# One opening stage for a two-block transformer kernel: loads and first norm joined

## The diff under test

The two first stages become one. The tokens get a semaphore for each tile, so the sum of squares of a tile waits for that tile alone. Behind the tokens come only the identity part of the tables (64 KB) and the first norm's gain rows, which are turned by themselves; then the two weight blocks; then the small loads, the rest of the tables and the rotary table. ScalarE takes a one-element square root before its first tile. All five tiles have their own buffer for the scaled rows, where there were two; the turned tiles go through four PSUM banks, where there were eight. The gain columns and lambda are worked out behind the norm.

```diff
+            for t, (t0, n) in enumerate(TILES1[1:], 1):
+                sp.dma_start(h[0:n, t, :], x[t0 - META:t0 - META + n, :]).then_inc(tokens[t], 16)
+            sp.dma_start(m.masks[:, 0:P], dram["masks"][:, 0:P]).then_inc(s["first"], 16)
+            sp.dma_start(mix_rows[:], dram["mix_norm_g"][0].rearrange("(k p) -> k p", p=P)).then_inc(s["first"], 16)
+            m.send_blocks(sp, 2)
+            sp.wait_ge(s["cleared"], 1)
             ...small loads, now counted by s["small"]
-            sp.dma_start(turns[:], dram["turns"]).then_inc(m.turns_loaded, 16)
-            m.send_blocks(sp, 2)
-            sp.wait_ge(m.tokens_loaded, 16 * (1 + len(TILES1)))
-            sp.wait_ge(m.turns_loaded, 16)
+            sp.dma_start(m.masks[:, P:], dram["masks"][:, P:]).then_inc(s["small"], 16)
+            sp.dma_start(turns[:], dram["turns"]).then_inc(turns_loaded, 16)
+            sp.wait_ge(turns_loaded, 16)

+        def _(act):
+            act.wait_ge(s["cleared"], 1)
+            nc.scalar.activation(ss[:, 1, 0:1], m.eps[:], ACT.Sqrt)
+            for i, t in enumerate(range(1, nt, 2)):
+                act.wait_ge(tokens[t], came[t])
+                nc.scalar.activation(junk[0:n, 1, :], h[0:n, t, :], ACT.Square, scale=D ** -0.5,
+                                     accum_out=ss[0:n, 0, t:t + 1]).then_inc(s["act_squared"], 1)
+            act.wait_ge(s["squared"], -(-nt // 2))
+            nc.scalar.activation(ss[:, 1, :], ss[:, 0, :], ACT.Sqrt, bias=m.eps[:, 0:1]).then_inc(s["root"], 1)
+            act.wait_ge(s["inverse"], 1)
+            for t, (_, n) in enumerate(TILES1):
+                nc.scalar.activation(normed[0:n, t, :], h[0:n, t, :], ACT.Copy,
+                                     scale=ss[0:n, 2, t:t + 1]).then_inc(s["normed"], 1)
+            act.wait_ge(sums, 2)
+            nc.scalar.activation(ls[:, 2:4], ls[:, 0:2], ACT.Exp).then_inc(exps, 1)

+        def _(dve):
+            for i, t in enumerate(range(0, nt, 2)):
+                dve.wait_ge(tokens[t], came[t])
+                nc.vector.tensor_tensor_reduce(... accum_out=ss[0:n, 0, t:t + 1]).then_inc(s["squared"], 1)
+            ...reciprocal, mix_cols from PSUM, the ten evictions
+            dve.wait_ge(s["small"], 16 * n_small)
+            ...two lambda sums, the copy of all gain columns, lambda
-        setup_stage(m, h, turns, work, names)
-        m.close()
-        norm_stage(m, "n1", rows_of(h, TILES1, [(hn, "mix_g")]), m.arena + work)
+        opening_stage(m, h, hn, turns, names, 20480 + feat)
         m.close()
```

More of the change, by code:

```diff
@@ L622, in multiply, with opening_stage @@
         return ins
-def setup_stage(m, h, turns, rows, names):
+def opening_stage(m, h, hn, turns, names, at):
     nc, ps, dram = m.nc, m.ps, m.dram
[L628 to L634, removed]
+    nt = len(TILES1)
+    normed = m.area("n1_normed", [P, nt, D], at)
+    at += 4 * nt * D
+    junk = m.area("n1_junk", [P, 2, D], at)
+    at += 8 * D
+    stage = m.area("gain_rows", [P, 2, P], at)
+    lq = m.area("lambda_rows", [P, 4, 64], at + 1024)
+    lw = m.area("lambda_work", [P, 2, 64], at + 2048)
+    ls = m.area("lambda_sums", [P, 4], at + 2560)
+    mix_rows = m.area("mix_rows", [KD, P], at + 2592)
+    mix_cols = m.area("mix_cols", [P, KD], at + 3104)
+    ss = m.area("n1_ss", [P, 3, nt], at + 3136)
+    s = {name: m.sem("n1_" + name) for name in
+         "cleared first small mix_turned mix_taken squared act_squared root inverse normed turned evicted".split()}
+    gains_turned = m.sem("gains_turned")
     sums = m.sem("lambda_sums_ready")
     exps = m.sem("lambda_exps_ready")
-    m.tokens_loaded = m.sem("tokens_loaded")
-    m.turns_loaded = m.sem("turns_loaded")
-    at, m.col_of, loads = 0, {}, []
+    turns_loaded = m.sem("turns_loaded")
+    tokens = [m.sem(f"tokens{t}_loaded") for t in range(nt)]
+    came = [32] + [16] * (nt - 1)
+    to, m.col_of, loads = 0, {}, []
     for name, src in names:
         k = src.shape[0]
[L642 to L647, removed]
+        if to < P and to + k > P:
+            to = P
+        m.col_of[name] = to
+        loads.append((src, to // P, to % P, k))
+        to += k
+    assert to <= 2 * P
     n_small = 1 + len(loads) + 4 + 2 + 2
@@ L653, in _ @@
             x = dram["x"][0]
-            sp.dma_start(h[0:META, 0, :], dram["meta_tokens"]).then_inc(m.tokens_loaded, 16)
-            sp.dma_start(h[META:P, 0, :], x[0:P - META, :]).then_inc(m.tokens_loaded, 16)
+            sp.dma_start(h[0:META, 0, :], dram["meta_tokens"]).then_inc(tokens[0], 16)
+            sp.dma_start(h[META:P, 0, :], x[0:P - META, :]).then_inc(tokens[0], 16)
             for t, (t0, n) in enumerate(TILES1[1:], 1):
-                sp.dma_start(h[0:n, t, :], x[t0 - META:t0 - META + n, :]).then_inc(m.tokens_loaded, 16)
@@ L662, in _ @@
+            m.send_blocks(sp, 2)
+            sp.wait_ge(s["cleared"], 1)
+            for src, g, to, k in loads:
+                sp.dma_start(stage[to:to + k, g, :], src).then_inc(s["small"], 16)
             for i, name in enumerate(("lambda_q1", "lambda_k1", "lambda_q2", "lambda_k2")):
-                sp.dma_start(lq[:, i, :], dram[name].to_broadcast([P, 64])).then_inc(small, 16)
+                sp.dma_start(lq[:, i, :], dram[name].to_broadcast([P, 64])).then_inc(s["small"], 16)
             for i, src in enumerate((dram["b_q_gain_2"], dram["k_gain_2"].unsqueeze(0))):
-                sp.dma_start(m.gpe[:, i, :], src[:, NOPE:].to_broadcast([P, ROPE])).then_inc(small, 16)
+                sp.dma_start(m.gpe[:, i, :], src[:, NOPE:].to_broadcast([P, ROPE])).then_inc(s["small"], 16)
@@ L666, in _ @@
             for i, name in enumerate(("a_ig_bias_2", "a_fg_bias_2")):
                 sp.dma_start(m.gate_bias[:, MH * i:MH * (i + 1)],
-                             dram[name].to_broadcast([P, MH])).then_inc(small, 16)
-            sp.dma_start(turns[:], dram["turns"]).then_inc(m.turns_loaded, 16)
-            m.send_blocks(sp, 2)
-            sp.wait_ge(m.tokens_loaded, 16 * (1 + len(TILES1)))
-            sp.wait_ge(m.turns_loaded, 16)
+                             dram[name].to_broadcast([P, MH])).then_inc(s["small"], 16)
@@ L674, in _ @@
+            sp.dma_start(m.masks[:, P:], dram["masks"][:, P:]).then_inc(s["small"], 16)
+            sp.dma_start(turns[:], dram["turns"]).then_inc(turns_loaded, 16)
+            sp.wait_ge(turns_loaded, 16)
         @block.tensor
         def _(pe):
-            pe.wait_ge(small, 16 * n_small)
-            for g in range(2):
-                ins = pe.transpose(ps[:, g, 0:P], stage[:, g, :], m.ident)
-            ins.then_inc(turned, 1)
+            pe.wait_ge(s["first"], 32)
+            pe.transpose(ps[:, 4, 0:KD], mix_rows[:], m.ident[0:KD, 0:KD]).then_inc(s["mix_turned"], 1)
@@ new lines, in _ @@
+            u = 0
+            for t, (_, n) in enumerate(TILES1):
+                pe.wait_ge(s["normed"], t + 1)
+                for half in range(2):
+                    if u >= 4:
+                        pe.wait_ge(s["evicted"], u - 3)
+                    for k in range(4):
+                        f = 4 * half + k
+                        ins = pe.transpose(ps[:, u % 4, k * P:k * P + n], normed[0:n, t, f * P:(f + 1) * P],
+                                           m.ident[0:n, 0:n])
+                    ins.then_inc(s["turned"], 1)
+                    u += 1
@@ new lines, in _ @@
+            pe.wait_ge(s["small"], 16 * n_small)
+            for g in range(2):
+                ins = pe.transpose(ps[:, 5, g * P:(g + 1) * P], stage[:, g, :], m.ident)
+            ins.then_inc(gains_turned, 1)
+        @block.scalar
+        def _(act):
+            act.wait_ge(s["cleared"], 1)
+            nc.scalar.activation(ss[:, 1, 0:1], m.eps[:], ACT.Sqrt)
+            for i, t in enumerate(range(1, nt, 2)):
+                n = TILES1[t][1]
+                act.wait_ge(tokens[t], came[t])
+                nc.scalar.activation(junk[0:n, 1, :], h[0:n, t, :], ACT.Square, scale=D ** -0.5,
+                                     accum_out=ss[0:n, 0, t:t + 1]).then_inc(s["act_squared"], 1)
+                act.wait_ge(s["act_squared"], i + 1)
+            act.wait_ge(s["squared"], -(-nt // 2))
+            nc.scalar.activation(ss[:, 1, :], ss[:, 0, :], ACT.Sqrt, bias=m.eps[:, 0:1]).then_inc(s["root"], 1)
+            act.wait_ge(s["inverse"], 1)
+            for t, (_, n) in enumerate(TILES1):
+                nc.scalar.activation(normed[0:n, t, :], h[0:n, t, :], ACT.Copy,
+                                     scale=ss[0:n, 2, t:t + 1]).then_inc(s["normed"], 1)
+            act.wait_ge(sums, 2)
+            nc.scalar.activation(ls[:, 2:4], ls[:, 0:2], ACT.Exp).then_inc(exps, 1)
@@ L683, in _ @@
             step = m.dve_steps.on(dve)
-            nc.vector.memset(stage[:], 0.0).then_inc(cleared, 1)
             nc.vector.memset(m.eps[:], EPS)
-            dve.wait_ge(small, 16 * n_small)
+            nc.vector.memset(ss[:], 1.0)
+            nc.vector.memset(stage[:], 0.0).then_inc(s["cleared"], 1)
```

(29 more changed lines are left out.)

## The computation

```python
meta = jnp.broadcast_to(meta_tokens.astype(x.dtype)[None], (B, N_META, D_MODEL))
h = jnp.concatenate([meta, x], axis=1)            # (1, 528, 1024)
...
xf = h.astype(jnp.float32)
y = xf * lax.rsqrt(jnp.mean(xf * xf, axis=-1, keepdims=True) + NORM_EPS)
hn = (y * g.astype(jnp.float32)).astype(h.dtype)
proj = jnp.einsum('bld,dp->blp', hn, w_in[l])     # 1024 -> 3072
lam = jnp.exp(sum(lq1 * lk1)) - jnp.exp(sum(lq2 * lk2)) + lam_init
```

## The kernel as it stood

| what | before |
| --- | --- |
| median of 3 runs | 2412.07 us (2405.59 to 2413.85) |
| the profiled execution: its time, its span | 2414.9 us, 2413.0 us |
| TensorE, VectorE, ScalarE busy over the span | 93%, 71%, 58% |
| 0 to 17 us: TensorE busy, DMA share | 0.00 us, 0.58 |
| 17 to 20 us: TensorE busy, DMA share | 0.69 us, 0.99 |
| 20 to 34 us: TensorE busy, DMA share | 6.64 us, 0.30 |
| 34 to 60 us: TensorE busy, DMA share | 24.15 us, 0.20 |
| 60 to 129 us: TensorE busy, DMA share | 69.00 us, 0.23 |
| granted TensorE clock, 0 to 129 us and 129 to 300 us | 1.00 and 0.93 of full speed |

### Its profile

One profiled execution on the slowest core, in us unless ns is written; L12 is line 12 of the kernel. 1 busy time (PEld: TensorE's weight loads), 2 busy tenths in 40 slices (PEclk: granted clock), 3 DMA queues, 4 the chain that ended last, 5 costly groups with the idle time before them and its releaser, 6 DMA issues. The chain is left out here.

```text
span 2413.0 us, 31507 instructions
## 1 busy us (share of the span) xinstructions
PE 2252.2 (93%) x11325; PEld 1624.8 (67%) x11325; DVE 1704.1 (71%) x2206; ACT 1405.9 (58%) x1845; POOL 298.3 (12%) x141
## 2 busy tenths in 40 slices
PE   5998897899999999999999999799999987989989
PEld 5996666455555556555555565477797776877767
DVE  4426645689888998888888988645755546785654
ACT  3334445577767777677767776555455444665543
POOL 0007102011111111111111110120000000020000
PEclk9999897899999999999999999899999998999999
DMA  3232023799999999999999999512221130131200
GB/s 122 76 105 88 18 84 113 283 360 381 375 373 375 367 381 375 370 383 369 378 370 371 380 377 364 213 53 87 88 71 53 53 127 27 55 115 45 105 1 35
DMA packets 175241, 504.82 MB, mean 209 GB/s; under 512 B 12960, under 2 KB 53568, under 8 KB 175152
## 3 DMA queue, kind: packets, MB, share of 16 engines
q1 hardware_dynamic: 171568, 494.98, 55.4%
q0 software_dynamic: 3584, 8.66, 1.6%
HBM read 492.85 MB, written 10.75 MB: 209 GB/s over the span
## 5 line engine op out<-in xcount | busy, mean ns | idle before, releaser
L1566 DVE TENSOR_TENSOR pieces_low<-pieces,pieces_high 128x2048 fp32r<-128x2048 f32 x384 | 873.6, 2290 | 126.8 <-ACT pieces_high L1522 124.1
L1522 ACT ACTIVATE pieces_high<-pieces 128x2048 fp32r<-128x2048 f32 x384 | 732.8, 1916 | 267.0 <-PE ps L1453 266.7
L1453 PE MATMUL ps<-pieces_high,ex_x 128*66 128x512 f32 x2048 | 567.5, 394 | 5.1 <-DVE ex_hidden L1576 3.0
L1453 PEld LDWEIGHTS ps<-pieces_high,ex_x 128*66 128x66 f32 x2048 | 277.4, 137 | 193.3 <-issue 5.0
L536 DVE TENSOR_TENSOR in_w<-ring,in_w 128x256 fp32r<-128x256 f32 (+4 forms) x364 | 175.1, 486 | 257.4 <-ACT in_w L530 255.5
L1453 PE MATMUL ps<-pieces_low,ex_x 128*66 128x512 f32 x1024 | 319.8, 393 | 0.0
L1453 PE MATMUL ps<-pieces_high,ex_h 128*66 128x512 f32 x1024 | 290.2, 395 | 10.8 <-DVE pieces_low L1566 9.0
L530 ACT ACTIVATE in_w<-ring 128x256 fp32r<-128x256 f32 (+4 forms) x364 | 159.8, 441 | 221.3 <-PE ps L621 88.6
L1959 PE MATMUL ps<-hn_split,in_w 128*128 128x512 f32 (+1 forms) x888 | 228.6, 408 | 5.5 <-DVE hn_split L536 2.7
L1453 PEld LDWEIGHTS ps<-pieces_high,ex_h 128*66 128x66 f32 x1024 | 137.4, 137 | 109.7 <-DVE pieces_low L1566 19.8
L485 PE MATMUL ps<-out_w,out_a 128*128 128x512 f32 (+1 forms) x816 | 193.3, 399 | 13.8 <-DVE out_a L536 12.5
(11 more groups left out here) (424 smaller groups left out, 2674.9 us busy)
## 6 DMA issues: line engine op xcount, KB each, us to landing
pieces<-in_w_gate SPq DMA_DIRECT2D x128, 1024.0 KB, 7.3
pieces<-in_w_up SPq DMA_DIRECT2D x128, 1024.0 KB, 7.8
pieces<-in_w_down SPq DMA_DIRECT2D x128, 1024.0 KB, 8.5
ring<-in_a_w_in SPq DMA_DIRECT2D x24, 1024.0 KB, 5.1
ring<-in_w_in SPq DMA_DIRECT2D x12, 1024.0 KB, 4.9
ring<-in_b_w_in SPq DMA_DIRECT2D x4, 2048.0 KB, 7.9
ring<-in_a_w_out SPq DMA_DIRECT2D x2, 3072.0 KB, 11.4
ring<-in_b_w_out SPq DMA_DIRECT2D x2, 3072.0 KB, 14.3
```

Of the source, the lines that this page charges most:

```text
L1453: ins = pe.matmul(ps[0:CAP, banks + c, :], parts[a][:, k0 + k, :], w[b][:, k, c * 512:(c + 1) * 512], start=start and k == 0 and a == b == ...
L1522: nc.scalar.activation(m.high[:, n % NSPLIT, :], m.pieces[:, n % NPIECE, :], ACT.Copy).then_inc(high_done, 1)
L1566: nc.vector.tensor_tensor(m.low_part[:, n % NSPLIT, :], m.pieces[:, n % NPIECE, :], m.high[:, n % NSPLIT, :].bitcast(F32), ALU.subtract).t ...
```

## On the chip

Change in run time: -0.31%.

Over 20 runs of each kernel the median fell from 2412.29 us (2403.86 to 2417.88) to 2404.61 us (2399.73 to 2410.15). The ratio is 0.9969, with a 95% interval from 0.9959 to 0.998, so the change takes 0.31% off, 7.7 us at the medians and 5 to 10 us by the interval.

The account below looks back on a forecast made before the run. Only latency was taken to set the pace in the opening, the rest following stage by stage; 10.5 us for the last tile, then sum, root, turns, gains gave a projection start 11.4 us earlier: 2401 us, range 2394 to 2407 us.

Parts of the forecast that it names:

- the opening: Kernel start up to the projection: projection starts at 22.7 us instead of 34.1 us, 11.4 us less, 0.47%.
- what paces the norm, and its first 20 us: First norm: last tile lands at 10.5 us, scaled rows at 12.4 us, then 8.7 us paced by turns and evictions, to 21.1 us.
- the small loads are sent by about 15 us and the rotary table by 16 us: Load queue, behind 2 MB of weights: they should land at 17 to 20 us, before VectorE needs them.
- The gain and lambda work: Opening, moved behind the evictions: its 1.55 us are paid again there, from 21.1 to 22.7 us.
- the sum: Opening's times added up from the last tile's landing at 10.5 us to the projection's start at 22.7 us.
- an earlier start moves the end by as much: Whole kernel: the rest follows stage by stage, so the opening's 11.4 us should come off the end.
- The way to slower that the forecast named: Opening and behind 129 us: tokens some 8 us later, stage open to 34 us, clock adds 3 us: 2415 us; slower by over 0.3%: 0.03.

## Looking back

### Why the prediction was nearly right, and where it was not

**The main cause.** The kernel became faster because the first norm no longer waits for two dozen small loads: its sums of squares start at 5.8 us instead of 19.6 us. This was tested in a kernel that differs from the one after in one point, that the two weight blocks are sent last. When its sums were also held back until the small loads were there, the projection started 10.1 us later (33.18 against 23.08 us), and the kernel took 2410.42 us, 0.9999 of the time before [0.9986, 1.0011], instead of 2396.77 us. In the kernel after, about a third of that gain is lost again in the same stage because the weight blocks go ahead of the small loads (3.5 us), and a quarter of it because TensorE's clock fell in the gap in front of the projection (2.6 us).

**The forecast time.** Forecast were 2401 us, 11 us less; measured were 2404.61 us, 7.7 us less, within the range of 2394 to 2407 us. That it fell within is partly luck: the forecast counted on 11.4 us from the opening and the trace shows 4.95 us there, and 2412.29 us less 4.95 us would be 2407.3 us, just outside. That it would be faster held; whether by more than 0.3%, which was given a chance of 0.80, lies on the edge: the ratio is 0.9969, with an interval of 0.9959 to 0.998.

**Right: what paces the norm, and its first 20 us.** Forecast were the last token tile at 10.5 us, its sum done at 11.8, the first scaled rows at 12.4, and 21.1 us as the time by which the turns and evictions (VectorE's writing out of the turned tiles from PSUM) are over. Measured were 10.44, 11.66, 12.38 and 20.58 us. The table load of 1.28 us did move to the front; the one for the exponential of lambda, which stood there before, now runs at 17.70 us, where ScalarE had nothing else to do. The Trainium skill, "ScalarE: Activation LUTs", section "What ACT_TABLE_LOAD costs", gives about 1283 ns for it; this trace agrees with 1.28 us.

**Wrong: "the small loads are sent by about 15 us and the rotary table by 16 us", landed before VectorE needs them.** They were sent by 19.6 and 20.5 us. The two weight blocks themselves take the queue 1.47 us to send, and the first small load behind them took it 4.21 us; with the weight blocks last the same load took 0.31 us. Without these 3.9 us the last small load would have been there at about 20.7 us, an estimate from 24.62 - 3.9, when the evictions ended. As it was, VectorE waited 4.04 us, until 24.6 us, for the last of them, the rest of the tables, which the change had put behind the others and still counts among the small loads. The gain and lambda work behind the wait took 1.4 us, as forecast (1.55). The projection started at 26.56 us and not at 22.7 us. With the weight blocks last it started at 23.08 us, held by the first weight block, and the kernel took 2396.77 us, 0.994 of the time before [0.9919, 0.9962]: nearly all of the forecast start of the projection was there to be had, by another order of sending. What the sum had mis-sized is the time to send: it counted the sends at their old pace and left out that one can stall. Busy DMA engines alone do not bring the stall: their share was 1.04 during it, but with the weight blocks last it was 1.03 from 4.9 to 6.4 us and the sends there took about 0.3 us each.

**Left out: the clock.** The forecast held that an earlier start moves the end by as much. TensorE's first product moved by 7.55 us (35.85 to 28.30 us), the first result only by 4.95 us. Before the change, 2.49 us lay between the turns of the norm and the first product, at full clock; now 8.7 us lie between, with two turns in them, and the granted clock went to 0.50, the 1.2 GHz level, from about 24 to 34 us. With TensorE kept at work over that gap by turns whose output nobody uses, the clock stayed at 1.00 and the first result came 3.2 us earlier, 2.55 us of it by the clock. Filling only part of the gap did not help: with 1.4 and 2.3 us of idleness left, the clock still fell, later, and rose at the same moment. The length of the last idle stretch alone does not decide it, since the 2.49 us before the change brought no fall. The Trainium skill, "TensorE: Matmul & The Clock Gate", section "Part 1: The HAM clock gate", says that the array is at 1.2 GHz when it has been idle and comes to 2.4 GHz only by sustained work; the granted clock here agrees (0.50 from about 24 to 34 us, 1.00 behind that).

**The way to slower that the forecast named** was half true in kind. In it the weight blocks delayed the tokens by 8 us, the small loads and the rotary table kept the stage open to 34 us, and a lower clock behind 129 us added 3 us. The stage was kept open for 4 us and not for 11. The tokens were not seen to be delayed: the last tile's sum started at 10.44 us, and between 9.90 and 10.75 us in the three kernels that send the weights last and hold nothing back. The clock cost 2.6 us, but at 24 to 34 us; from 129 to 300 us it was granted 0.95 after the change and 0.93 before.

**The sum that remains.** In the traces the opening gives 4.95 us; the medians give 7.7 us, with 4.8 to 9.9 us by the interval (0.41% and 0.2% of 2412 us). The two do not contradict each other. Whether something of the 2.7 us between is a real effect of the earlier start on later stages stays open. The stretch from the attention's first GpSimd instruction to a table load of the router, the same work in every kernel, took 178.2 us in the trace before, 172.4 us in the one after, 178.2 us again with the weight blocks last (180.22 to 358.37 us), 175.6 us with the sums held back too, and 172.0 to 172.5 us in the four kernels with idle turns. The granted clock fell at different moments in them, and a spread of 6 us is nearly as large as the whole effect. For the same reason the times cannot show the 2.55 us of the clock: with the gap filled the kernel took 2401.69 us, and with it half filled, where the trace of the opening gained nothing, 2400.91 us.

### What to carry to other kernels

Put the loads that the first long work needs in front, and give each tile its own semaphore: a norm that waited for 24 unrelated small loads lost 10 us here. But count the small loads' way out as well as their size: a queue that was given 4 MB in its first 6 us stalled at the next send, so look in the new trace at the time of each send, and send what the stage's own end waits for ahead of what only the next stage needs. When work moves forward on TensorE, look for the gap it leaves behind: a gap of some microseconds in front of a stage that TensorE bounds can cost a stretch at half clock, and a filling that is not complete may not save it, as here.

### What the runs showed of the hardware

- A send from a queue can take much longer than usual: 4.21 us for a 6 KB load behind 2.1 MB of tokens and 2 MB of weights, 0.31 us for the same load behind the tokens alone. It took 3.85 and 3.83 us in two more kernels with the weights ahead. What the queue waits for in such a send these traces do not show. The time that landing took after a send was the same: what waited for the rest of the tables, the last of the small loads, started 5.0 us after their send in both orders (19.59 to 24.62 us; 13.79 to 18.78 us with the weights last and the sums held back).
- The column of the granted clock can show 1.00 where TensorE is slow. Here are, in the kernel after, the weight loads of the first turns and of the later ones, and then the projection's products at the recorded 0.50 and at 1.00 (each row: instructions, shortest, median and longest in ns, first and last start):

```profile
L697 PEld LDWEIGHTS ps<-masks,n_normed x17: 182/230/231, 13.6 to 16.8; 128*128 128x128 f32 x17
...
L697 PEld LDWEIGHTS ps<-masks,n_normed x22: 133/140/142, 17.1 to 19.4; 128*128 128x128 f32 x14, 16*128 16x128 f32 x8
...
L621 PEld LDWEIGHTS ps<-hn_split,in_w x26: 286/330/333, 28.3 to 33.8; 128*128 128x128 f32 x26
...
L621 PEld LDWEIGHTS ps<-hn_split,in_w x197: 187/188/193, 34.4 to 60.0; 128*128 128x128 f32 x197
```

  The weight loads of the first turns are 1.6 times as long as those of the later ones, as the projection's at 0.50 are 1.8 times as long as at 1.00. That the first turns ran at the low level too is read from these durations; the column says 1.00 from the start of the trace. Transfers beside them are no rival, since before the change the first turns were as slow with a DMA share of 0.00. Before the change the same rise fell into the norm's turns (230 ns up to 30.5 us; the projection's weight loads took their full-clock 188 ns from the first at 35.9 us), where it was paid once; after it, it is paid in the turns and again in the projection.
- The fall of the clock came not at the start of a gap, and at another distance from the last turn in each kernel: about 4.2 us behind it in the kernel after, 1.4 us with the weight blocks last, and 4.3 us with the sums held back too, where TensorE was already 0.6 us into the products. The 2.49 us of idleness before the change brought none, while a full-clock stretch of 3.7 us of turns followed by 1.4 and 2.3 us of idleness did not prevent it.
